# The second channel tile of a mixing projection as three rounded products

**Trace summary.** One profiled execution on the slowest core, in us unless ns is written; L12 is line 12 of the kernel. 1 busy time (PEld: TensorE's weight loads), 2 busy tenths in 40 slices (PEclk: granted clock), 3 DMA queues, 4 the chain that ended last, 5 costly groups with the idle time before them and its releaser, 6 DMA issues. The chain is left out here.

```text
span 2246.6 us, 29987 instructions
## 1 busy us (share of the span) xinstructions
PE 2180.7 (97%) x12257; PEld 1325.8 (59%) x12258; DVE 985.8 (44%) x1397; ACT 696.3 (31%) x1105; POOL 93.6 (4%) x139
## 2 busy tenths in 40 slices
PE   8999999999999999999999999999999999999998
PEld 6887885788788877768887753333333333333332
DVE  4565684666475468546648742111111111112111
ACT  4443332444343353234426642111111111111111
POOL 5000020000000001100002000000000000000000
PEclk9999999999999999999999999999999999999999
DMA  8763421687397442149655579999999999999998
GB/s 295 248 228 104 152 77 54 228 264 242 96 307 243 162 144 96 43 132 295 233 178 160 204 297 422 429 429 428 428 429 428 429 428 428 429 428 429 429 428 356
DMA packets 192725, 632.38 MB, mean 281 GB/s; under 512 B 31280, under 2 KB 127552, under 8 KB 166256
## 3 DMA queue, kind: packets, MB, share of 16 engines
q1 hardware_dynamic: 192624, 630.93, 72.6%
HBM read 629.82 MB, written 1.07 MB: 281 GB/s over the span
## 5 line engine op out<-in xcount | busy, mean ns | idle before, releaser
L412 PE MATMUL banks<-ffn_room 128*128 128x512 f32 x1920 | 453.7, 392 | 0.0
L412 PEld LDWEIGHTS banks<-ffn_room 128*128 128x128 f32 x1920 | 357.6, 188 | 72.6
L529 DVE TENSOR_TENSOR ffn_room<-memory,ffn_room 128x2048 fp32r<-128x2048 f32 x124 | 280.8, 2291 | 97.3 <-ACT ffn_room L489 97.2
L3118 DVE TENSOR_SCALAR attend_words<-banks 128x512 f32<-128x512 f32 x32 | 22.1, 692 | 564.1 <-PE banks L2854 564.1
L489 ACT CAST ffn_room<-memory 128x2048 fp32r<-128x2048 f32 x124 | 232.2, 1903 | 68.3 <-PE banks L430 64.7
L430 PE MATMUL banks<-ffn_room 128*128 128x512 f32 x1056 | 248.2, 390 | 0.3
L2854 PE MATMUL banks<-memory 128*64 128x512 f32 x1088 | 244.4, 598 | 0.0
L430 PEld LDWEIGHTS banks<-ffn_room 128*128 128x128 f32 x1056 | 197.7, 188 | 42.7 <-DVE ffn_room L568 2.1
L2854 PEld LDWEIGHTS banks<-memory 128*64 128x64 f32 x1088 | 75.7, 137 | 151.8 <-issue 149.7
L2854 PE MATMUL banks<-attend_later,memory 128*64 128x512 f32 x672 | 152.1, 594 | 0.1
L495 ACT ACTIVATE memory<-banks 128x256 f32<-128x256 f32 x88 | 33.8, 385 | 344.3 <-PE banks L412 321.3
(11 more groups left out here) (462 smaller groups left out, 2684.6 us busy)
## 6 DMA issues: line engine op xcount, KB each, us to landing
memory<-in_ffn_w SPq DMA_DIRECT2D x132, 1024.0 KB, 7.2
memory<-in_w_gate_up SPq DMA_DIRECT2D x62, 2048.0 KB, 22.2
attend_later<-in_w_gate_up SPq DMA_DIRECT2D x39, 2048.0 KB, 23.5
memory<-in_w_down SPq DMA_DIRECT2D x25, 2048.0 KB, 24.2
attend_later<-in_w_down SPq DMA_DIRECT2D x19, 2048.0 KB, 23.0
attend_words<-in_w_gate_up SPq DMA_DIRECT2D x17, 2048.0 KB, 22.3
memory<-in_w_in SPq DMA_DIRECT2D x32, 1024.0 KB, 6.6
memory<-in_w_ada SPq DMA_DIRECT2D x32, 768.0 KB, 4.9
```

The costliest lines, as they stand in the source:

```text
L412: m = nc.tensor.matmul(psum[:, GU + tt, :], x_parts[:, xp, k, tt * P:tt * P + P], rows, start=(n == 0), stop=(n == 3 * KD - 1))
L529: tt_op(b, chip.ring[:, chip.slot(base + i), :], a.bitcast(F32), ALU.subtract).then_inc(chip.used, 1)
L3118: ts(room.gate, psum[:, GATE_BANK, :], 7.0, None, ALU.min).then_inc(s["g_ready"], 1)
```

**Old kernel.**

- profiled execution: 2248.24 us, span 2246.6 us
- PE, DVE, ACT busy: 2180.7 us (97%), 985.8 us (44%), 696.3 us (31%)
- mean granted TensorE clock: 0.997
- mixing, first layer: starts at 210.8 us
- unit 4 and 5, both (L914): 11.77 us of PE in each layer
- units 6 and 7, each (L893): 7.20 and 7.09 us in each layer
- PE idle before the first L914 matmul: none in either layer
- second layer, first load of tile 3: issued at 808.0 us, landed 6.3 us later
- second layer, L1164 (just before unit 4): starts at 816.86 us, lasts 0.66 us

**Computes.**

```python
for l in range(DEPTH):                       # DEPTH = 2
    x = layer_norm(ALPHA * x + swiglu_half(x, ffn1_w1[l], ffn1_w3[l], ffn1_w2[l]), ...)
    h = x @ w_in[l]                          # 256x1024 @ 1024x3360, float32
    (a_u, a_v, b_qkv, b_z, b_beta, b_decay, c_q, c_k, c_v, c_r, c_g) = jnp.split(h, split_at, axis=-1)
    out_a = spatial_gating(...)
    out_b = gated_deltanet(b_qkv, ...)       # conv, silu, then a chunked scan
    out_c = gla(c_q, c_k, c_v, c_r, c_g, ...)
    mix = jnp.concatenate([out_a, out_b, out_c], axis=-1) @ w_out[l]
    x = layer_norm(ALPHA * x + mix, ...)     # then the second feed-forward half
```

**Modification.** Tile 3 joins the tiles in rounded parts. Its two rounded copies go to 4096 words that are written by other steps later in the stage (`bk`, `scaled_q`, `qdT`, `u` and a part of `ob`). ScalarE makes the two copies between `evac(1)` and `evac(2)`; VectorE's loop over `IN_PARTS` gets two more subtractions, which stand ahead of `finish_x`.

```diff
-IN_PARTS = (1, 2)
+IN_PARTS = (1, 2, 3)
...
+    more = rounded("more", w.at, 4096)
     bk = per_head(w.take(1024))
...
-    lead_rooms = (chip.tmp_rounded, free[:, 2048:4096], late[:, 0:2048], late[:, 2048:4096])
+    lead_rooms = (chip.tmp_rounded, free[:, 2048:4096], late[:, 0:2048], late[:, 2048:4096],
+                  more[:, 0:2048], more[:, 2048:4096])
...
             lead(2, 0)
             lead(2, 1)
-            for n in range(1, 4):
-                evac(n)
+            evac(1)
+            lead(3, 0)
+            lead(3, 1)
+            evac(2)
+            evac(3)
```

**Predicted.** TensorE was taken to set the pace through units 4 to 7. Stalls of 4.2 and 1.4 us less savings of 2.8 us made 2.8 us longer: 2251.4 us predicted, range 2248.2 to 2255.5.

**Outcome.** The edit hardly moved the run time (+0.42%).

The kernel after takes 2258.89 us (median of 5, 2257.07 to 2259.87) against 2249.07 us before (median of 5 in the same comparison): ratio 1.0042, 95% interval 1.0031 to 1.0054. It is slower by 9.8 us.

What follows compares the result with a forecast made beforehand.

Steps and rivals of the forecast that it cites:

- TensorE's saving: Units 6 and 7: rounded products remove about 1.25 us of TensorE each; about 1.4 us a layer counts, 2.8 in all.
- unit 6's saving: Unit 6: the gate products behind it wait for VectorE's L1497, so only about 0.25 us of the saving counts.
- unit 7's: Behind unit 7 VectorE is idle for 2.45 us, so this unit's saving of about 1.25 us counts in full.
- The path of the loss: Before unit 4: evac(2) stands behind two casts of 1.9 us each that need tile 3's loads, so unit 4 stalls.
- One further step: VectorE's two further subtractions fit into its idle time before unit 5 ends, with finish_x still done in time.
- the stalls: Unit 4 waits for evac(2): 4.2 us in layer one, 1.4 us in layer two.
- the landing of the second load: Tile 3's second load: layer one's casts counted without a further wait; in layer two it lands about 2 us behind the first.
- the half clock: Layer one's stall drops the clock, unit 4 runs at half speed for some microseconds: about 2254.5 us, 3 in 10.

Runs made afterwards that it cites:

- both orders: The change with evac(2) ahead of tile 3's casts and VectorE's finish_x ahead of its two tile 3 subtractions; 2248.49 us, ratio 1.0002.
- TensorE filled: The change plus filling matmuls nobody reads on TensorE before unit 4 (10 in layer one, 6 in layer two); 2262.42 us, ratio 1.0061.

**Why the prediction was wrong.**

**The main cause of the outcome.** The change makes ScalarE wait for two weight loads before it takes unit 2 out of its PSUM bank, and TensorE's unit 4 needs that bank. In the traces unit 4 starts 5.15 us late in the first mixing and 3.17 us late in the second, and TensorE's granted clock falls to 0.50, in the first mixing while it idles and in the second 1.0 us after it goes on, so that units 4 and 5 take another 1.6 and 1.5 us. This is shown: with only ScalarE's two waits and casts put into the kernel before, it took 2261.47 us against 2248.47; with the eviction moved ahead of the casts, in a kernel that otherwise has all of the change, unit 4 started on time in both layers and the median was 2252.74 us; with VectorE's order put right too, 2248.49 us. Kernel before 2249.07, the change 2258.89.

**What was right.** TensorE's saving was sized well. The prediction said that unit 6's saving would mostly drown in the wait for VectorE's gate logarithms and that unit 7's would count, about 1.4 us a layer. The traces show 1.36 and 1.35 us a layer between the gate product and the transposes behind unit 7, with this new wait of TensorE:

```profile
256.05 0.50 PE L962 MATMUL banks<-mix_room,memory 128*128 128x136 f32 x2 [0.91 <-DVE mix_room L1502]
```

And VectorE's idle time ahead of the turned keys is 1.08 us where it was 2.45 us before:

```profile
266.44 0.42 DVE L1522 COPY mix_room<-banks 128x256 f32<-128x256 f32 x1 [1.08 <-PE banks L981]
```

The path of the loss, evac(2) behind two casts behind two loads, was named as well. One further step held by luck: that VectorE's two subtractions fit into its idle time. They did so only because unit 4 was late; in the kernel with the eviction moved ahead, the gate product behind unit 5 waited 1.3 us for VectorE in layer one.

**Mis-sized: the stalls.** The forecast was 4.2 us in layer one and 1.4 us in layer two. They measured 5.15 and 3.17 us, so this term was 2.7 us short. The step that failed is the landing of the second load. In layer one the sum counted the two casts as back to back behind the first load; in layer two it put the second load about 2 us behind the first, by estimate. In the change it landed 2.6 and 2.7 us behind the first, and ScalarE waited a further 0.70 and 0.75 us for it. In layer two the first load was 0.9 us later as well (18.5 us into the mixing, 17.6 in the trace before), but its cast still ended before the second load landed, so that this did not count. The trace of the kernel before had the landings: the second load was issued at 226.3 us in layer one and at 809.9 us in layer two. Its line in the first window, and that of both loads of layer two (the second is the maximum):

```profile
DMA to landing us min/median/max: 7.6/7.6/7.6
...
DMA to landing us min/median/max: 6.3/7.4/8.5
```

That is 23.1 and 21.6 us into the mixings, 2.7 and 4.0 us behind the first load. With one cast of 1.9 us and the eviction's 0.5 us behind it, and unit 4 due at 20.5 us, the stalls come to 5.0 and 3.5 us, 8.5 us in all where 8.3 were measured.

**Mis-weighed: the clock.** The prediction gave the half clock 3 chances in 10, in layer one only. It came in both layers, after a stall of 5.15 and of 3.17 us, and cost 1.6 and 1.5 us, where the prediction had priced it at 3.1 us for one layer. The trace of before already had the case: at its start TensorE was nearly idle for under 4 us, and 0.50 was granted behind it. With a stall of 4.2 us forecast, 3 in 10 was low. The Trainium skill, in TensorE: Matmul & The Clock Gate, Part 1: The HAM clock gate, says that the throttled state is the default and that activity lifts it. By that rule the clock falls with a stall and comes back with work, and the trace agrees: in layer one 0.52 was granted from 232 to 234 us, within the idle time that began at 230.3 us, and 1.00 again from 240 us on.

**Not seen at all: the issue gap of layer two.** In the second mixing the stretch of small products between the inverse and the scan took 37.30 us in place of 34.50 us, 2.8 us or about a quarter of the loss. TensorE waited 2.06 us where it had waited 0.78 us before, and the clock fell to half behind it (from:to, length, PE busy, granted clock, DMA share, GB/s):

```profile
908.00:910.00 2.00, 0.60 (x21) 1.00 0.41 158
910.00:912.00 2.00, 1.34 (x35) 0.83 0.00 0
912.00:914.00 2.00, 2.00 (x44) 0.50 0.03 8
914.00:916.00 2.00, 2.00 (x63) 0.82 0.00 0
```

The wait itself is 1.3 us of the 2.8; the rest is that the products took 1.5 us longer, with the clock at half for 3.4 us of them. The cause is that TensorE waits for its next instructions, at a place that depends on how many instructions stand ahead of the stretch. The change has 32 further matmul records and 32 further weight loads a layer. With just as many from tiny products in the kernel before, the gap in layer two was 2.38 us and the stretch 37.03 us; with twice as many it was 0.50 us and 34.42 us there, while layer one got a gap of 2.42 us and a stretch of 37.19 us. The traces show the fetch: every such gap ends 1.2 to 1.6 us after a packet of 16384 bytes on the profile's `instruction` queue has landed, and the gaps stand at TensorE's instructions 3267, 3522 to 3523, 11202 to 11204 and 11460, multiples of 256 apart to within two. The Trainium skill, in Runtime: NRT & Kernel Launch, Instruction fetch mechanics, says that instructions are fetched in blocks and that crossing a block is mostly hidden. The trace agrees on the blocks; in this stretch of short products the crossing is not hidden, as 2.06 us of it are waited for. Why the packet comes no earlier is not shown. The output projection's two weight loads are under way just then, and in the microsecond ahead of the packet the DMA share is 0.79 to 1.04 in all 16 stretches, so that it waits behind them is likely; no run moves those loads.

**The sum.** In the traces: stalls 8.3, clock at unit 4 3.1, savings -2.7, layer two's gap with its clock 2.8, layer one's small rest 0.4: 11.9 us. The forecast had 5.6 - 2.8 = 2.8 us. The medians differ by 9.8 us. Executions of one kernel scatter by several microseconds, and part of that lies outside the mixings. In the traced execution with both orders put right (2252.91 us, the slowest of its ten), the clock fell in the attention stage (PE busy, granted clock, DMA share, GB/s), where the execution traced after the change had 1.00:

```profile
1320.00:1340.00 20.00, 19.34 (x86) 0.66 0.53 207
```

**Left open.** The run with the eviction first has a median 4.3 us above the kernel before and 4.3 us above the run with both orders, while the traces account for 1.4 and 1.3 us. Its traced execution was the fastest one, at a mean granted clock of 0.998; the six executions above 2252 us had 0.994 to 0.997, so a lower clock somewhere goes with the missing time, and no trace shows where. And even with both orders right the rounded tile gains nothing (ratio 1.0002, 0.9993 to 1.0012): 2.2 us are won ahead of the inverse, and 2.2 us are given back behind it in layer two, by the traces.

**What to carry to other kernels.**

An engine that works in program order passes a wait on to everything behind it: put evictions that another engine's next unit needs ahead of any step that waits for a DMA, and size such a stall by the landing of the last load that it needs, read from the trace for each layer. A stall of TensorE as long as these (5.2 and 3.2 us) should be priced with the half clock behind it, here 1.6 and 1.5 us. Where a change adds instructions to TensorE's stream, compare the waits for `issue` and the packets of the `instruction` queue in later stretches of short products in both traces before the loss is put down to the change's own steps.

**What the runs showed of the hardware that I had not expected.**

The clock fell during a stream of one-column float32 products, though the profile counts TensorE as busy all the time. In the run with 16 of them a layer:

```profile
230.09 5.14 PE L1167 MATMUL banks<-memory 128*128 128x1 f32 x32
```

```profile
230.00:232.00 2.00, 2.00 (x21) 0.99 1.05 393
232.00:234.00 2.00, 2.00 (x11) 0.50 1.03 385
234.00:236.00 2.00, 2.00 (x10) 0.50 1.05 391
```

The 32 records took 5.1 us, 0.16 us each, and the clock fell with TensorE at 2.00 of 2.00 us busy. The gate product behind unit 5 came 6.7 us late in both layers, nearly as late as in the change in layer one. With 256-column products in the same place, put into the changed kernel's stall, the clock stayed at 1.00.

TensorE can wait for its own instructions. They come in packets of 16384 bytes, and the waits lie at fixed places of its stream, 256 instructions (products and weight loads) apart or a multiple of that. So the same wait can sit in either of two equal stretches of the program, depending on how many instructions stand ahead: 2.38 us in layer two with 16 tiny products a layer, 2.42 us in layer one and 0.50 us in layer two with 32. A wait of 2 us or more was followed by the half clock in three of six cases (2.06 us in the change and with the eviction first, 2.68 us with TensorE filled), and not in the other three (2.06 us with both orders right, 2.38 and 2.42 us with tiny products).
